# Strassen's algorithm for four of eleven chunk pairs of a feed-forward's second product

### What does this kernel compute?

```python
def swiglu(x, w_gu, w_down):
    gate, up = jnp.split(x @ w_gu, 2, axis=-1)
    return (jax.nn.silu(gate) * up) @ w_down

def reference(...):
    h = x
    for i in range(DEPTH):                     # DEPTH is 1
        h = h + 0.5 * swiglu(rmsnorm(h, ffn1_norm[i]), ffn1_w_gu[i], ffn1_w_down[i])
        h = h + hybrid_mixer(rmsnorm(h, mix_norm[i]), w_in[i], ...)
        h = h + 0.5 * swiglu(rmsnorm(h, ffn2_norm[i]), ffn2_w_gu[i], ffn2_w_down[i])
        ple_gate = jax.nn.sigmoid(rmsnorm(h, ple_norm[i]) @ w_ple_gate[i])
        h = h + ple_gate * (p[i] @ w_ple_proj[i])
    return rmsnorm(h, final_norm)
```

### What was edited?

The activations (256 tokens, two token tiles 1 and 2) by a chunk pair (chunks 1 and 2), times the pair's two chunks of weights by two halves of the columns, is a product of 2x2 blocks. For pairs 1, 3, 5 and 7 of each feed-forward it is made with seven block products in place of eight. VectorE makes four sums of activation blocks (`token_sums`) and splits them; GpSimd makes four sums of weight blocks (`weight_sums`) into the next slot of `raw`. A pair becomes two units: A (four chunks loaded, three of them split) and B (no load, four sums split). Three of the seven products gather in banks of their own (`turn`, `side`) over the four pairs, and VectorE adds them to `h` at the end of the last B (`shared_products`). The other seven pairs stay plain units N, of 4, 4, 4 and 2 chunks per half. The load of `fgain` moves behind the last B of the second feed-forward. Some tiles move in SBUF, and the schedule of the mixer is numbered anew.

```diff
-DOWN_CH = [4, 4, 4, 4, 4, 2]
+S_PARTS = [1, 3, 5, 7]
+N_PARTS = [(0, 2), (4, 6), (8, 9), (10,)]
+DOWN = [("A", 0, 0), ("B", 0, 0), ("N", 0, 0), ("A", 0, 1), ("B", 0, 1), ("N", 0, 1), ("A", 0, 2), ("B", 0, 2),
+        ("A", 0, 3), ("B", 0, 3), ("N", 0, 2), ("N", 0, 3), ("N", 1, 0), ("N", 1, 1), ("N", 1, 2), ("N", 1, 3)]
...
+            def weight_sums(f, i):
+                u = U_DOWN[f] + DOWN.index(("A", 0, i))
+                r = [raw[:, u % RING, k * N:(k + 1) * N] for k in range(4)]
+                t = [raw[:, (u + 1) % RING, k * N:(k + 1) * N] for k in range(4)]
+                step = 2 * (NS * f + i)
+                pool.wait_ge(raw_in[u % RING], 32 * loads_before(u))
+                pool.wait_ge(lo_ready, u + 1 - (RING - 1))
+                if NS * f + i:
+                    pool.wait_ge(t_ready, NS * f + i)
+                nc.gpsimd.tensor_tensor(t[0], r[3], r[2], ALU.subtract).then_inc(t_step, 1)
+                nc.gpsimd.tensor_tensor(t[1], r[1], r[3], ALU.subtract)
+                pool.wait_ge(t_step, step + 1)
+                nc.gpsimd.tensor_tensor(t[2], r[1], t[0], ALU.subtract).then_inc(t_step, 1)
+                pool.wait_ge(t_step, step + 2)
+                nc.gpsimd.tensor_tensor(t[3], r[0], t[2], ALU.subtract).then_inc(t_ready, 1)
...
             for b in range(NB):
                 act_turn(b)
+                if b in (NB - 3, NB - 2):
+                    weight_sums(0, b - (NB - 3))
+            weight_sums(0, 2)
+            weight_sums(0, 3)
...
+            def strassen(f, i, u):
...
+                product(turn[:, 0, :], a11, sa, 2)
+                if first:
+                    acc_free(B_DOWN[f])
+                ins = product(p2, a12, sa, 0)
+                if not first:
+                    ins = product(p3, s4, sa, 1)
+                    ins.then_inc(unit_done, 1)
+                pe.wait_ge(lo_ready, u + 2)
+                product(turn[:, 1, :], s1, sb_, 0)
+                product(side[:, 1, :], s3, sb_, 1)
+                product(side[:, 0, :], s2, sb_, 2)
+                ins = product(p4, a22, sb_, 3)
+                if first:
+                    acc_free(B_DOWN[f] + 1)
+                    ins = product(p3, s4, sa, 1)
+                ins.then_inc(unit_done, 2 if first else 1)
...
-                for n in range(2):
-                    B = B_DOWN[f] + n
-                    acc_free(B)
-                    for k in range(6):
...
+                for x, (kind, n, i) in enumerate(DOWN):
+                    if kind == "A":
+                        strassen(f, i, U_DOWN[f] + x)
+                    elif kind == "N":
+                        plain(f, n, i, U_DOWN[f] + x)
...
+            def shared_products(f):
+                dve.wait_ge(unit_done, U_DOWN[f] + S_END)
+                dve.wait_ge(p1_copied, f + 1)
+                c0, c1 = slice(0, N), slice(N, D)
+                p1, u2, u3 = [shared[:, k, :] for k in range(3)]
+                at_u2 = mark(V.scalar_tensor_tensor(out=u2, in0=side[:, 0, :], scalar=0.5, in1=p1, op0=ALU.mult, op1=ALU.add))
+                V.tensor_tensor(h[:, 0, c0], h[:, 0, c0], p1, ALU.add)
+                dve.wait_ge(dve_step, at_u2)
+                at_u3 = mark(V.scalar_tensor_tensor(out=u3, in0=side[:, 1, :], scalar=0.5, in1=u2, op0=ALU.mult, op1=ALU.add))
+                at_h = mark(V.tensor_tensor(h[:, 0, c1], h[:, 0, c1], u2, ALU.add))
+                dve.wait_ge(dve_step, at_u3)
+                V.tensor_tensor(h[:, 1, c0], h[:, 1, c0], u3, ALU.add)
+                at_h1 = mark(V.tensor_tensor(h[:, 1, c1], h[:, 1, c1], u3, ALU.add))
+                dve.wait_ge(dve_step, at_h)
+                V.scalar_tensor_tensor(out=h[:, 0, c1], in0=turn[:, 1, :], scalar=0.5, in1=h[:, 0, c1], op0=ALU.mult, op1=ALU.add)
+                dve.wait_ge(dve_step, at_h1)
+                V.scalar_tensor_tensor(out=h[:, 1, c1], in0=turn[:, 1, :], scalar=0.5, in1=h[:, 1, c1], op0=ALU.mult, op1=ALU.add
+                                       ).then_inc(shared_read, 1)
...
+            def token_sums(f, b, par):
+                a11, a21, a12, a22 = [view(act_in[:, par, :], [[P, 4], [1, 32]], 32 * k) for k in range(4)]
+                s1, s2, s3, s4 = [s_in[:, k * P:(k + 1) * P].rearrange("p (i e) -> p i e", i=4) for k in range(4)]
+                dve.wait_ge(act_back, b * 64 + (NB * f + 1) * 64)
+                V.tensor_tensor(s1, a21, a22, ALU.add).then_inc(s_step, 1)
+                V.tensor_tensor(s3, a11, a21, ALU.subtract)
+                dve.wait_ge(s_step, b + 2 * NS * f)
+                V.tensor_tensor(s2, s1, a11, ALU.subtract).then_inc(s_step, 1)
+                dve.wait_ge(s_step, b + (2 * NS * f + 1))
+                V.tensor_tensor(s4, a12, s2, ALU.subtract).then_inc(s_ready, 1)
...
+                for x in range(ND):
+                        u = U_DOWN[f] + x
...
+                        if x == S_END:
+                            shared_products(f)
...
+                        if x == 11:
                             resid(2 * f + 1, 0, 0.5)
                             h_squares(f)
...
+                        if x < 14:
                             split(u + RING)
```

More of the change, by code:

```diff
@@ L48 @@
 WIN_BLOCKS = [("qk_g", QK_G), ("q_m", Q_M), ("k_m", K_M), ("v_m", V_M), ("v_g", V_G), ("g_g", G_G)]
-DOWN_CH = [4, 4, 4, 4, 4, 2]
[L52 to L57, removed]
+S_PARTS = [1, 3, 5, 7]
+N_PARTS = [(0, 2), (4, 6), (8, 9), (10,)]
+DOWN = [("A", 0, 0), ("B", 0, 0), ("N", 0, 0), ("A", 0, 1), ("B", 0, 1), ("N", 0, 1), ("A", 0, 2), ("B", 0, 2),
+        ("A", 0, 3), ("B", 0, 3), ("N", 0, 2), ("N", 0, 3), ("N", 1, 0), ("N", 1, 1), ("N", 1, 2), ("N", 1, 3)]
+ND = len(DOWN)
+NS = len(S_PARTS)
+S_END = DOWN.index(("B", 0, NS - 1)) + 1
+U_GU = [0, 38 + ND]
+U_DOWN = [22, 60 + ND]
+U_WIN = 22 + ND
+U_WOUT = 34 + ND
+U_PROJ = 60 + 2 * ND
+U_GATE = 62 + 2 * ND
 GATE_UNITS = [(0, 0), (1, 0), (0, 1), (1, 1)]
@@ L93 @@
-DVE_STEPS = ["h11", "lo38", "lo39", "lr", "g_sq", "z", "dot", "lo40", "zmin", "la", "q_sq", "lo41", "Z0", "Z1", "lv0", "lo42",
-             "sc0", "lo43", "rc0", "sc1", "pr0", "sc2", "rc1", "Z2", "pr1", "rc2", "lv1", "Z3", "lv2", "lo44", "pr2", "sc3",
-             "lv3", "rc3", "lo45", "pr3", "pv0", "lo46", "lo47", "pv1", "lo48", "pvg", "gg", "pv2", "o_g", "pv3", "lo49"]
+    (39, 3): ["lr_a"],
+    (40, 3): ["lr"],
+    (41, 0): ["T_r", "z"],
+    (44, 0): ["lv0"],
+    (44, 1): ["T_k0", "T_k1"],
@@ new lines @@
+    (44, 3): ["sc0.0", "sc0.1"],
+    (45, 1): ["sc1.0", "sc1.1"],
+    (45, 2): ["lv1", "sc2.0", "sc2.1"],
+    (47, 0): ["lv2"],
+    (47, 2): ["sc3.0", "sc3.1", "lv3"],
+    (48, 3): ["pv0", "pv1"],
+    (49, 1): ["pvg0"],
+    (49, 3): ["pvg1"],
+    (50, 0): ["pv2"],
+    (51, 1): ["pv3"],
+    (51, 2): ["T_o0", "T_o1"],
+}
+ACT_STEPS = ["hi42", "h11", "tabE", "hi43", "nat0", "hi44", "T_r", "z", "nat1", "T_a", "hi45", "hi46", "T_g0", "T_g1", "dg",
+             "nat2", "T_k0", "T_k1", "T_q", "hi47", "sc0", "nm0", "sc1", "sc2", "nm1", "hi48", "nat3", "hi49", "nm2", "hi50",
+             "hi51", "sc3", "nm3", "pv0", "nat4", "pv1", "hi52", "nat5", "pvg", "pv2", "groot", "pv3", "hi53"]
@@ L103, in chunks_of, with down_of, loads_before @@
 def chunks_of(u):
-    for d in U_DOWN:
-        if d <= u < d + 12:
-            return DOWN_CH[(u - d) % 6]
-    return 2 if U_PROJ <= u < U_GATE else CH
+    if down_of(u):
+        kind, _, i = down_of(u)
+        return {"A": 3, "B": 4}.get(kind) or 2 * len(N_PARTS[i])
+    return 2 if U_PROJ <= u < U_GATE else CH
+def down_of(u):
+    for d in U_DOWN:
+        if d <= u < d + ND:
+            return DOWN[u - d]
+    return None
+def loads_before(u):
+    return sum(1 for v in range(u % RING, u + 1, RING) if (down_of(v) or "N")[0] != "B")
 def h_backs(i):
@@ L220, in build @@
         hT_lo = sb("hT_lo", [P, KC, T], F32R)
+        shared = nc.alloc_sbuf_tensor_at("shared", [P, 3, N], F32, offset=top[0] - 2 * KC * T * 4)
         ident = sb("ident", [P, P])
@@ L255, in build @@
         h_in = at("h_in", 52, [P, 2 * N])
+        s_hi = at("s_hi", 54, [P, NS, 4 * P], F32R)
+        s_lo = at("s_lo", 62, [P, NS, 4 * P], F32R)
+        s_in = at("s_in", 70, [P, 4 * P])
         gain_rows0 = at("gain_rows0", 55, [KC, P])
[L258 to L263, removed]
+        gain_rows = at("gain_rows", 72, [32, P])
+        gain_sq = at("gain_sq", 73, [32, P])
+        rel = at("rel", 74, [BUCKETS, 32])
+        relT = at("relT", 74.5, [32, BUCKETS])
+        bias_row = at("bias_row", 75, [MH, BIAS_W])
+        lrw = at("lrw", 76.5, [P, KC, LR])
         E = at("E", 0, [P, 8, 2 * T])
@@ L349, in build @@
         act_lo = sem("act_lo")
+        s_step = sem("s_step")
+        s_ready = sem("s_ready")
+        s_hi_ready = sem("s_hi_ready")
+        s_lo_ready = sem("s_lo_ready")
+        t_step = sem("t_step")
+        t_ready = sem("t_ready")
+        p1_copied = sem("p1_copied")
+        shared_read = sem("shared_read")
+        fgain_in = sem("fgain_in")
         h_turned = sem("h_turned")
```

(127 more changed lines are left out.)

67 lines of the change are left out of this document (33 added, 34 removed).

### What does the profiler show before the change?

One profiled execution on the slowest core, in us unless ns is written; L12 is line 12 of the kernel. 1 busy time (PEld: TensorE's weight loads), 2 busy tenths in 40 slices (PEclk: granted clock), 3 DMA queues, 4 the chain that ended last, 5 costly groups with the idle time before them and its releaser, 6 DMA issues.

```text
span 510.0 us, 6953 instructions
## 1 busy us (share of the span) xinstructions
PE 501.7 (98%) x2464; PEld 409.7 (80%) x2464; DVE 335.2 (66%) x461; ACT 278.7 (55%) x361; POOL 102.9 (20%) x191
## 2 busy tenths in 40 slices
PE   8999999999999999999999999999999999999994
PEld 5888888888888888887787887888888888888883
DVE  4687556656566476788986875666565565474765
ACT  5784454443544366877675655544534543443747
POOL 1304232222220202220421020232222322120200
PEclk9999999999999999999999999999999999999998
DMA  7999888687778857749466849897778868648402
GB/s 257 379 303 369 268 248 256 212 230 241 220 253 293 263 196 256 299 151 333 111 222 208 286 162 335 274 279 219 227 245 254 244 222 231 224 137 276 158 8 82
DMA packets 77289, 120.25 MB, mean 236 GB/s; under 512 B 6190, under 2 KB 44760, under 8 KB 77136
## 3 DMA queue, kind: packets, MB, share of 16 engines
q1 hardware_dynamic: 67776, 93.34, 57.6%
q0 software_dynamic: 9184, 26.25, 15.1%
q10 hardware_dynamic: 304, 0.33, 0.2%
HBM read 107.56 MB, written 13.91 MB: 238 GB/s over the span
## 4 chain that ended last, share of the span: by engine, by line
PE 95%; DVE 2%; DMA 1%; ACT 1%; issue 0%; POOL 0%; ACTq 0%; DVEq 0%
PE acc L638 90%; PE side L638 2%; PE turn L638 2%; PE turn L678 1%; DMA h_in<-h_dram 1%; DMA h_dram<-h_sq 1%; DVE w_lo L1459 0%; ACT w_hi L1098 0%; DVE hT_lo L1477 0%; DVE h_sq L1495 0%; DVE h L1518 0%; DVE h L1935 0%; DVE gate L1934 0%; ACT res L1432 0%; DVE hT_lo L1530 0%
## 5 line engine op out<-in xcount | busy, mean ns | idle before, releaser
L1459 DVE TENSOR_TENSOR w_lo<-raw,w_hi 128x2048 fp32r<-128x2048 f32 (+1 forms) x86 | 191.1, 2225 | 92.5 <-ACT w_hi L1098 92.4
L1098 ACT ACTIVATE w_hi<-raw 128x2048 fp32r<-128x2048 f32 (+1 forms) x86 | 160.3, 1867 | 103.6 <-PE acc L638 103.3
L638 PE MATMUL acc<-w_hi,hT_hi 128*128 128x512 f32 x496 | 194.5, 393 | 0.5 <-ACT w_hi L1346 0.3
L638 PE MATMUL acc<-w_hi,hT_lo 128*128 128x512 f32 x496 | 193.1, 390 | 0.0
L638 PE MATMUL acc<-w_lo,hT_hi 128*128 128x512 f32 x496 | 193.0, 389 | 0.0
L638 PEld LDWEIGHTS acc<-w_hi,hT_hi 128*128 128x128 f32 x496 | 93.0, 188 | 21.9 <-issue 1.9
L638 PEld LDWEIGHTS acc<-w_hi,hT_lo 128*128 128x128 f32 x496 | 93.1, 188 | 19.6
L638 PEld LDWEIGHTS acc<-w_lo,hT_hi 128*128 128x128 f32 x496 | 93.1, 188 | 19.0 <-DVE w_lo L1857 0.4
L547 POOL DMA_DIRECT2D act_in<-act_dram x92 | 50.1, 551 | 118.9 <-DMA act_dram<-act_sq 117.4
L638 PE MATMUL acc<-w_hi,a_hiT 128*128 128x512 f32 x176 | 68.5, 389 | 0.0
L638 PE MATMUL acc<-w_lo,a_hiT 128*128 128x512 f32 x176 | 68.5, 389 | 0.0
(11 more groups left out here) (207 smaller groups left out, 342.2 us busy)
## 6 DMA issues: line engine op xcount, KB each, us to landing
raw<-in_ffn_w_gu SPq DMA_DIRECT2D x82, 512.0 KB, 5.2
raw<-in_ffn_w_down SPq DMA_DIRECT2D x40, 512.0 KB, 5.3
raw<-in_w_in SPq DMA_DIRECT2D x24, 512.0 KB, 5.8
act_dram<-act_sq POOLq DMA_DIRECT2D x23, 256.0 KB, 5.5
act_in<-act_dram POOLq DMA_DIRECT2D x92, 64.0 KB, 3.6
raw<-in_w_out SPq DMA_DIRECT2D x8, 512.0 KB, 5.3
raw<-in_w_ple_gate SPq DMA_DIRECT2D x8, 512.0 KB, 5.1
raw<-in_ffn_w_gu SPq DMA_DIRECT2D x10, 256.0 KB, 6.0
```

Of the source, the lines that this page charges most:

```text
L638: return nc.tensor.matmul(o, lhsT, rhs, start=start, stop=stop, skip_group_check=True)
L1098: A(hi, raw[:, slot, :nk * N], ACT.Copy).then_inc(hi_ready, 1)
L1459: V.tensor_tensor(lo, raw[:, slot, :nk * N], hi.bitcast(F32), ALU.subtract).then_inc(lo_ready, 1)
```

### What were the times without the change?

| what | value |
|---|---|
| time, median of 3 runs | 512.43 us (512.0 to 512.79) |
| span of the profiled execution | 510.0 us |
| TensorE matmul busy | 501.7 us (98%), 2464 matmuls |
| VectorE busy | 335.2 us (66%) |
| ScalarE busy | 278.7 us (55%) |
| GpSimd busy | 102.9 us (20%) |
| mean granted TensorE clock | 0.996 |
| chain of waits, share on TensorE | 95% |

### What was expected?

The prediction took TensorE to bound both second products: 512.4 us less 5.4 us for 24 saved matmuls gives 507.0, plus 0.8 us of waits for a late split gives 507.8 us, range 506.6 to 511.6.

### What happened to the run time?

Change in run time: +9.2%.

The kernel after the change takes 559.89 us (557.69 to 561.53, 4 runs) against 512.61 us before: slower by 9.2%, ratio 1.0923 (95% interval 1.0895 to 1.0951).

What follows compares the result with a forecast made beforehand.

Steps and rivals of the forecast that it cites:

- The saving: Both second products: four chunk pairs in two feed-forwards save 24 matmuls of 0.225 us, 5.4 us, all on the path.
- VectorE's load: Both second products: extra splits and shared products raise VectorE's work to some 46 us in 56.7, which fits.
- the term for late splits: Second products: short units leave less lead, so TensorE waits 0.8 us in all for a late split.
- the ring: Units' slots in the second products: lead falls to 30 to 33 matmuls, about 7 us, where there were 72.
- The rival: Second products: GpSimd's sums hold up VectorE's subtractions, TensorE waits 3-4 us each, 514 us; with other stalls one chance in eight.

### Why was the prediction wrong?

It forecast 507.8 us, range 506.6 to 511.6, from 5.4 us saved and 0.8 us of late splits. The kernel took 559.9 us.

- **The saving was right in its count.** 24 matmuls fewer, at 0.225 us each, are there (2440 for 2464). With GpSimd's sums cut to 8 columns the first second product ran without a gap in 57.10 us with 252 matmuls, for 59.40 us with 264 before.
- **VectorE's load was right only without the sums.** Forecast: some 46 us of work in 56.7. Measured with the sums at 8 columns: 45.5 in 57.1, and TensorE never waited, so that load alone costs nothing. (A part was a little low: the products with banks of their own are four and take eight operations, 4.9 us, where seven and 4.5 us were reckoned.) With the sums in full VectorE was busy for 62.2 of the first stage's 72.9 us, because they lengthened its splits.
- **The step that failed is the term for late splits.** The prediction put 0.8 us on waits of TensorE for a late split. It weighed engines by their busy time and the ring by its lead, and took GpSimd's sums as ready when wanted. They are not. GpSimd works in order and waits for each turn through DRAM; the sums stand behind such a turn, ScalarE's split of unit B waits for them, VectorE's squares of the next block wait behind that split, and the next turn behind the squares. ScalarE waited 55.3 us for sums in all, and TensorE stood 9.6 us inside each stage. The sums on GpSimd are the main cause of the loss: with the sums cut to 8 columns the time fell from 559.9 to 528.9 us, 31 of the 47 us lost. Starting the sums of the first two pairs one block earlier, with all sums in full, brought it to 542.9 us: 17 us of it were the order of GpSimd's queue for those two. No run divides the other 14 us between the place of the later sums, their own length and the lengthening by VectorE. The trace says for TensorE's waits in the first stage that 4.2 and 1.4 us came behind sums that ran at nearly their own speed (5.2 and 5.5 us for four), and 3.4 and 0.6 us behind splits or sums that had been lengthened. Splitting unit B without waiting for its own sums brought only 550.8 us, since the sums then held the slots that they read.
- **The rival named the right engines and put too low a price on the waits.** It had GpSimd's sums hold up VectorE, at 1.36 us for a sum, 57 us of work for VectorE in each stage, 3 to 4 us of waits there, and 514 us in the end. Alone a sum took 1.3 us, and VectorE was busy for 62.2 and 58.8 us in the two stages, so these two were near. But the lengthening is mutual: beside VectorE's subtractions a sum took up to 3.3 us, and four of them 10.4 us where 5.2 were measured earlier in the same feed-forward; two splits took 8.6 us for 4.5. And it had nothing for the order of the queues, the tail and the clock: the waits were 9.6 us in each stage, and 16.4 us behind the two. The slowing by itself was harmless where nobody waited: with sixteen unread sums in the kernel before, TensorE stayed busy through all 60.1 us of the stage, VectorE having 36.9 us of work there. It was not harmless for what stood behind them in GpSimd's queue: that kernel still took 524.0 us for 512.0.
- **The tail was not looked at.** The prediction compared the whole stage's work and never asked when the first half of `h` is complete. Before the change that is 132 matmuls (29.7 us) ahead of the end of the stage, after it 84 (18.9 us), with the shared products and a split, 7 us, ahead of it on VectorE. The half then goes through DRAM and back and is split, 18.8 us in the first feed-forward and 16.9 in the second with the sums cut to 8 columns. This left gaps of 8.2 and 5.8 us in that run. With seven of the eight operations on the shared products left out and the residual moved up, the gap of the second feed-forward fell to 3.4 us, which is what 22.3 us of work in 18.9 leave. That of the first stayed at 7.9 us: there GpSimd's copies of the bias row, issued 15 to 16 us later than before the change, now held the turn back for 5.5 us. The time was 524.4 us. In the changed kernel itself these copies held the turn for 1.6 us. The turn ahead of the copies was not tried.
- **Gaps cost more than their length.** The prediction counted waits at par. Against the 48.3 us by which the span grew stand 35.6 us of gaps and up to 17.5 us of TensorE at 1.2 GHz, with 5.4 us saved. In the run with 8 columns two gaps, 14.0 us together, went with up to 8 us of clock.

Two stretches of the changed kernel that hold a gap show it (start and end us, length, then busy us and instructions of TensorE, its weight loads, VectorE, ScalarE and GpSimd; granted clock, DMA share, GB/s), and the matmuls behind the gap of 10.0 us:

```profile
150.00:160.00 10.00, 6.62 (x19) 4.97 (x18) 10.00 (x4) 3.80 (x3) 9.75 (x6) 0.70 0.28 105
...
200.00:212.00 12.00, 2.00 (x8) 1.33 (x7) 3.43 (x11) 3.78 (x6) 2.19 (x4) 0.72 0.56 188
```

```profile
211.55 0.63 PE L723 MATMUL acc<-w_lo,hT_hi 128*128 128x512 f32 x1
211.97 0.63 PE L723 MATMUL acc<-w_hi,hT_lo 128*128 128x512 f32 x1
```

These two start 0.42 us apart, where a matmul at 2.4 GHz follows after 0.225 us. In the first of the stretches VectorE and GpSimd are both busy for practically all of 10 us, which looks like good use; it is mostly one standing still for the other.

### What carries over to other kernels?

Before work is given to an engine that has time, write out what stands ahead of it in that engine's in-order queue, DMA waits included, and who waits for it in turn: 16 sums of 1.3 us in each of two feed-forwards cost 31 of the 47 us lost, where 5.4 us were to be saved. Where a stage gets shorter or its order changes, count again how far ahead of its end its first result is complete, and compare with the round trip that result makes before the next stage. Price a gap of TensorE above its length: here the clock added up to half of it again.

### What did the runs show of the hardware?

GpSimd's `tensor_tensor` on 128x512 f32 took 1.25 to 1.31 us where nothing held it, and mostly 2.7 to 3.35 us where it waited for VectorE's two-operand subtractions in SBUF. The lengthening is mutual: two splits that take 4.5 us alone took 8.6 us beside four sums of 1.3 us, three of which kept their 1.3 us while the fourth took 3.2. The Trainium skill, "SBUF — State Buffer", section "SBUF: two separate sides", says that VectorE with two SBUF inputs and a GpSimd operation reading SBUF share a port pair under an exclusive lock, so that the one that comes second waits for the whole instruction. The trace agrees: the two splits grew by 4.1 us, about three sums. VectorE's operations with one input in SBUF kept their time: in the kernel before with unread sums added, two residuals, which read a bank of PSUM and `h`, took 1.28 us in the midst of the sums, as they do without sums.

The same lock met small operations too: a sum of 8 columns, 0.20 us, took 1.5 and 1.7 us in the run with 8 columns where it fell beside a split.
